# Down projections of a gated MLP: high and low input side by side as 512 moving columns

### What does this kernel compute?

```python
D_MODEL = 1024; SEQ = 256; DEPTH = 2; D_FF = 3 * D_MODEL

def conv_gated_mlp(h, w_up, conv_w, conv_b, w_down):
    u = causal_dwconv(h @ w_up, conv_w, conv_b)
    gate, val = u[..., :D_FF], u[..., D_FF:]
    return (jax.nn.gelu(gate, approximate=True) * val) @ w_down

for l in range(DEPTH):
    ...
    h2 = rmsnorm(x, norm2_g[l]) * (1 + sc2) + sh2
    x = x + gt2 * conv_gated_mlp(h2, ffn_up[l], ffn_conv_w[l], ffn_conv_b[l], ffn_down[l])
return rmsnorm(x, final_g)
```

### What was edited?

The down pieces are taken output pair by output pair: three pieces (all 24 hidden tiles) for output tiles 0 and 1, then for 2 and 3, 4 and 5, 6 and 7, in PSUM banks 5 and 6, 0 and 1, 2 and 3, and 5 and 6 again. `GH` and `GL` become the two halves of one buffer `GHL`. For the first three output pairs a block of high weights meets high and low input as one matmul of 512 columns, in the two halves of a bank; the low weights meet the high input as before, in the first half. The halves are added at the residual, by two VectorE instructions per tile. The last output pair keeps the three matmuls of 256 columns. The residual of an output pair is now added inside VectorE's steps (`DN_ADDS`: in layer 0 in steps 3, 6 and 9, in layer 1 in steps 8, 9 and 10), that of the last pair behind them. In layer 1 the adaLN blocks come one step earlier, and so does their sum (`DN_SUMS`, behind piece 7 and not 8). The loops over down pieces are unrolled on TensorE and in the weight queue.

```diff
--- before.py
+++ after.py
...
     if GA <= k < OU:
         kind, n, k0, _ = UNITS[max(u for u, unit in enumerate(UNITS) if unit[2] <= k)]
         return PAIRS * l + (GA + 2 * n + k - k0 if kind == "gate" else MERGE + n)
+    if DN <= k:
+        q, i = divmod(k - DN, 3)
+        return PAIRS * l + DN + 4 * i + q
     return g
 
 
...
         return [b for u, unit in enumerate(UNITS) if unit[2] == k for b in unit_banks(u)]
     if OU <= k < UP:
         return [k - OU]
+    if DN <= k:
+        return down_banks((k - DN) // 3)
     return [g % 4]
+
+
+def down_banks(q):
+
+    return [[5, 6], [0, 1], [2, 3], [5, 6]][q]
 
 
 def unit_banks(u):
...
     count, out = [0] * 4, []
     for g in range(L * PAIRS):
         out.append(list(count))
-        if not DN <= g % PAIRS < PAIRS - 4:
+        if g % PAIRS < DN:
             for b in banks_of(g):
                 count[b] += 1
     return out
...
 
 DIRECT = (3, 7)
 UP_BLOCKS = [0] * 4 + [1, 0] * 10
-DN_BLOCKS = [[2, 2, 2, 2, 2, 1, 1, 1, 1, 0, 0, 0], [1, 1, 1, 1, 1, 1, 1, 1, 0, 0, 0, 0]]
-DN_SUMS = [{2: 5, 4: 6}, {8: 11}]
+DN_BLOCKS = [[2, 2, 2, 2, 2, 1, 1, 1, 1, 0, 0, 0], [2, 1, 1, 1, 1, 1, 1, 0, 0, 0, 0, 0]]
+DN_SUMS = [{2: 5, 4: 6}, {7: 11}]
+DN_ADDS = [{3: 0, 6: 1, 9: 2}, {8: 0, 9: 1, 10: 2}]
 LOGARITHM = "natural_log"
 LOG_EXP = "natural_log_exp_and_others"
 LEVELS = [M_U2, M_U4, M_U8, M_U16, M_U32]
...
         WLO = nc.alloc_sbuf_tensor_at("WLO", [P, 2, PAIR], F32R, offset=at_k + 16 * S * 4 + SKEW)
         HH = nc.alloc_sbuf_tensor_at("HH", [P, KT, S], F32R, offset=at_y)
         HL = nc.alloc_sbuf_tensor_at("HL", [P, KT, S], F32R, offset=at_tk + 8 * S * 4)
-        GH = nc.alloc_sbuf_tensor_at("GH", [P, FT, S], F32R, offset=at_g)
-        GL = nc.alloc_sbuf_tensor_at("GL", [P, FT, S], F32R, offset=at_r)
+        GHL = nc.alloc_sbuf_tensor_at("GHL", [P, 2, FT, S], F32R, offset=at_g)
+        GH, GL = GHL[:, 0], GHL[:, 1]
 
         OWR = nc.alloc_sbuf_tensor_at("OWR", [P, 2, PAIR], F32R, offset=at_r)
         OWT = nc.alloc_sbuf_tensor_at("OWT", [P, 2, PAIR], F32R, offset=at_tk)
...
...
...
                 for m in range(a, b):
                     if n and m % 2 == 0:
                         act.wait_ge(x_tile, 4 * (n - 1) + m // 2 + 1)
-                    elif n:
-                        g = PAIRS * ((n - 1) // 2) + (OU if n % 2 else PAIRS - 4) + m // 2
+                    elif n % 2:
+                        g = PAIRS * ((n - 1) // 2) + OU + m // 2
                         at = banks_of(g)[0]
                         act.wait_ge(bank_free[at], EMPTIED[g][at] + 1)
+                    elif n:
+                        act.wait_ge(x_odd, 4 * (n // 2 - 1) + m // 2 + 1)
                     A(H[:, m, :], X[:, m, :], ACT.Square).then_inc(x_sq, 1)
                 if b < KT:
                     return
...
                         m = 2 * j + i
                         if m < 6 or m == 7:
                             dve.wait_ge(pair_done, g + 1)
-                        elif g % PAIRS < UP:
+                        else:
                             dve.wait_ge(out_half, l + 1)
-                        else:
-                            dve.wait_ge(half_done, MLP * (l + 1))
                         V.scalar_tensor_tensor(X[:, m, :], residual_ps(g, j, i), scale[:, m:m + 1], X[:, m, :],
                                                ALU.mult, ALU.add).then_inc((x_tile, bank_free[banks_of(g)[0]])[i], 1)
+
+                def residual_down(q):
+
+                    g, scale = PAIRS * l + DN + 3 * q + 2, mod[:, 5 if l == 0 else 11, :]
+                    for t, b in enumerate(down_banks(q)):
+                        m = 2 * q + t
+                        if t:
+                            dve.wait_ge(pair_done, g + 1)
+                        else:
+                            dve.wait_ge(half_done, MLP * l + FT + 3 * q + 3)
+                        if q < 3:
+                            V.scalar_tensor_tensor(X[:, m, :], ps[:, b, 0:S], scale[:, m:m + 1], X[:, m, :], ALU.mult, ALU.add).then_inc(x_main, 1)
+                            dve.wait_ge(x_main, 6 * l + m + 1)
+                        part = ps[:, b, S:2 * S] if q < 3 else ps[:, b, 0:S]
+                        V.scalar_tensor_tensor(X[:, m, :], part, scale[:, m:m + 1], X[:, m, :], ALU.mult, ALU.add).then_inc((x_tile, x_odd)[t], 1)
 
                 g0 = PAIRS * l + UP
 
...
                         low(0, FT + n + 2)
                     if n - 1 in DN_SUMS[l]:
                         mod_vector(DN_SUMS[l][n - 1])
+                    if n in DN_ADDS[l]:
+                        dve.wait_ge(mod_ready, 6 if l == 0 else 12)
+                        residual_down(DN_ADDS[l][n])
                     mod_beside(DN_BLOCKS[l][n])
                 if l == 0:
                     norm_gain(col(1, "n1g", 0, 8), 6)
-                u = 5 if l == 0 else 11
-                dve.wait_ge(mod_ready, u + 1)
-                g1 = PAIRS * l + PAIRS - 4
-                for j in range(4):
-                    residual(g1 + j, j, mod[:, u, :])
+                residual_down(3)
             norm(4, col(0, "fg", 0, 8))
 
 
...
                     product(0, 2, H, h_ready, None, True)
                     product(0, 3, H)
                 else:
+                    pe.wait_ge(x_odd, 4 * l)
                     product(l, 0, H, h_ready)
                     pe.wait_ge(s_v12, 32)
                     for i in range(KT):
...
                         up(i, q)
 
 
-                def down(i, q, first=False):
-                    g = PAIRS * l + DN + q
-                    b = g % 4
-                    if first:
-                        emptied(g, b)
-                    for m in range(2):
-                        pe.wait_ge(lo_ready, i * 8 + (2 * (MLP * l + FT + q) + m + 1))
+                def down(q, i):
+
+                    n = 3 * q + i
+                    g = PAIRS * l + DN + n
+                    for m, b in enumerate(down_banks(q)):
+                        if i == 0 and q in (1, 2):
+                            emptied(g, b)
+                        if i == 0 and q == 3:
+                            pe.wait_ge(x_odd, 4 * l + 1)
+                        pe.wait_ge(lo_ready, 2 * (MLP * l + FT + n) + m + 1)
                         for k in range(KT):
-                            if first and q == 0 and m == 0:
-                                pe.wait_ge(g_ready, FT * l + k + 1)
-                            at = k if first else bass.ds(i * 8 + k, 1)
-                            last = passes(residual_ps(g, q, m), WH[:, q % 2, :], WLO[:, q % 2, :], m * KT + k, GH[:, at, :], GL[:, at, :],
-                                          first and k == 0 and (m == 0 or q == 3), False)
+                            at = KT * i + k
+                            if q == 0 and m == 0:
+                                pe.wait_ge(g_ready, FT * l + at + 1)
+                            w = slice((m * KT + k) * P, (m * KT + k + 1) * P)
+                            start, stop = at == 0, at == FT - 1
+                            if q < 3:
+                                MM(ps[:, b, :], WH[:, n % 2, w], GHL[:, :, at, :], start=start, stop=False, skip_group_check=True)
+                                last = MM(ps[:, b, 0:S], WLO[:, n % 2, w], GH[:, at, :], start=False, stop=stop, skip_group_check=True)
+                            else:
+                                last = passes(ps[:, b, 0:S], WH[:, n % 2, :], WLO[:, n % 2, :], m * KT + k, GH[:, at, :], GL[:, at, :], start, stop)
                         last.then_inc((half_done, pair_done)[m], 1)
 
-                for q in range(4):
-                    down(0, q, True)
-                    if q in DN_SUMS[l]:
-                        mod_sum(DN_SUMS[l][q])
-                pe.wait_ge(g_ready, FT * (l + 1))
-                if l == 0:
-                    for q in range(4):
-                        down(1, q)
-                        if 4 + q in DN_SUMS[l]:
-                            mod_sum(DN_SUMS[l][4 + q])
-                else:
-                    with pe.Fori(1, 2) as i:
-                        for q in range(4):
-                            down(i, q)
-                for q in range(4):
-                    down(2, q)
-                    if 8 + q in DN_SUMS[l]:
-                        mod_sum(DN_SUMS[l][8 + q])
+                for n in range(MLP - FT):
+                    down(n // 3, n % 3)
+                    if n in DN_SUMS[l]:
+                        mod_sum(DN_SUMS[l][n])
                 if l == 0:
                     norm_with_sum(2, 7)
                 else:
```

More of the change, by code:

```diff
@@ L452, in trunk_kernel @@
                                            sem("shift_of_first_pairs"))
+        x_main, x_odd = sem("residual_first_part"), sem("residual_odd_tile")
         x_tile, out_half = sem("residual_first_tile"), sem("out_first_tile")
@@ L536, in _ @@
                         rotated_rows(l, k - AT - 4)
-                with sp.Fori(1, (PAIRS - UP) // 4) as i:
```

(5 more changed lines are left out.)

### What does the profiler show before the change?

One profiled execution on the slowest core, in us unless ns is written; L12 is line 12 of the kernel. 1 busy time (PEld: TensorE's weight loads), 2 busy tenths in 40 slices (PEclk: granted clock), 3 DMA queues, 4 the chain that ended last, 5 costly groups with the idle time before them and its releaser, 6 DMA issues.

```text
span 1114.1 us, 24347 instructions
## 1 busy us (share of the span) xinstructions
PE 1096.3 (98%) x10172; PEld 1006.3 (90%) x10172; DVE 839.7 (75%) x1245; ACT 582.3 (52%) x894; POOL 125.6 (11%) x142
## 2 busy tenths in 40 slices
PE   8999999999999999999999999999999999999997
PEld 7889987888789999999989999888887999999997
DVE  4798998665478798987758899957545878888763
ACT  2266577622275666663455575772226556666533
POOL 0100000146002000001110000003530010000001
PEclk8999999999999999999999999999999999999999
DMA  9946555444145566668845546351513465555551
GB/s 379 340 161 224 175 193 210 153 153 154 60 168 227 189 241 230 230 241 288 313 153 190 189 158 231 151 208 59 212 56 151 161 256 189 188 185 183 216 209 38
DMA packets 41464, 214.88 MB, mean 193 GB/s; under 512 B 7936, under 2 KB 8320, under 8 KB 22048
## 3 DMA queue, kind: packets, MB, share of 16 engines
q1 hardware_dynamic: 29856, 171.65, 41.9%
q0 software_dynamic: 11520, 41.95, 10.5%
HBM read 212.01 MB, written 1.05 MB: 191 GB/s over the span
## 4 chain that ended last, share of the span: by engine, by line
PE 95%; DVE 2%; ACT 2%; issue 1%; DMA 0%; DVEq 0%; ACTq 0%
PE ps L1780 17%; PE ps L1778 17%; PE ps L1779 17%; PE ps L1967 6%; PE ps L1969 6%; PE ps L1973 6%; PE ps L1798 5%; PE ps L2078 5%; PE ps L1737 1%; PE ps L2252 1%; PE ps L1755 1%; PE ps L2069 1%; PE ps L2056 1%; PE ps L1994 1%; PE ps L1924 1%
## 5 line engine op out<-in xcount | busy, mean ns | idle before, releaser
L963 ACT ACTIVATE WH<-ring 128x1024 fp32r<-128x1024 f32 x144 | 151.9, 1060 | 164.6 <-PE ps L1780 157.4
L1628 DVE TENSOR_TENSOR WLO<-ring,WH 128x1024 fp32r<-128x1024 f32 x144 | 175.7, 1233 | 70.0 <-ACT WH L963 70.0
L1780 PE MATMUL ps<-HH,WLO 128*128 128x256 f32 x736 | 208.1, 283 | 0.0
L1779 PE MATMUL ps<-HL,WH 128*128 128x256 f32 x736 | 206.6, 281 | 0.0
L1778 PE MATMUL ps<-HH,WH 128*128 128x256 f32 x736 | 205.0, 279 | 0.0
L1780 PEld LDWEIGHTS ps<-HH,WLO 128*128 128x128 f32 x736 | 138.7, 188 | 0.0
L1778 PEld LDWEIGHTS ps<-HH,WH 128*128 128x128 f32 x736 | 138.5, 188 | 0.0
L1779 PEld LDWEIGHTS ps<-HL,WH 128*128 128x128 f32 x736 | 138.0, 188 | 0.0
L561 POOL DMA_DIRECT2D mring<-wmod_dram x80 | 43.2, 540 | 759.4 <-DVE macc L1113 447.6
L1780 PE MATMUL ps<-GH,WLO 128*128 128x256 f32 x384 | 108.3, 282 | 0.0
L1778 PE MATMUL ps<-GH,WH 128*128 128x256 f32 x384 | 108.2, 282 | 0.0
(11 more groups left out here) (403 smaller groups left out, 2592.7 us busy)
## 6 DMA issues: line engine op xcount, KB each, us to landing
ring<-wmain_dram SPq DMA_DIRECT2D x150, 1024.0 KB, 4.9
mring<-wmod_dram POOLq DMA_DIRECT2D x80, 512.0 KB, 5.0
G<-wmod_dram SPq DMA_DIRECT2D x3, 1024.0 KB, 9.7
R<-wmod_dram SPq DMA_DIRECT2D x3, 1024.0 KB, 17.5
TK<-wmod_dram SPq DMA_DIRECT2D x2, 1024.0 KB, 20.7
X<-x_t_dram SPq DMA_DIRECT2D x1, 1024.0 KB, 5.2
y_dram<-H SPq DMA_DIRECT2D x4, 256.0 KB, 2.2
SW<-small_dram SPq DMA_DIRECT2D x1, 512.0 KB, 13.8
```

The costliest lines, as they stand in the source:

```text
L963: A(WH[:, n % 2, part], ring[:, b, part], ACT.Copy).then_inc(hi_ready, 1)
L1628: V.tensor_tensor(WLO[:, n % 2, part], ring[:, b, part], WH[:, n % 2, part].bitcast(F32), ALU.subtract).then_inc(lo_ready, 1)
L1779: MM(out, w_high[:, at], low, start=False, stop=False, skip_group_check=True)
L1780: return MM(out, w_low[:, at], high, start=False, stop=stop, skip_group_check=True)
```

### How fast was the old version?

| | before |
|---|---|
| time, median of three runs (lowest to highest) | 1112.46 us (1112.19 to 1114.2) |
| span of the profiled execution | 1114.1 us |
| TensorE matmul busy | 1096.3 us (98%) |
| VectorE busy | 839.7 us (75%) |
| ScalarE busy | 582.3 us (52%) |
| chain that ended last | PE 95%, DVE 2%, ACT 2%, issue 1% |
| `ps<-GH,WH`, 128x256, x384 | 108.2 us, 281 ns of one |
| `ps<-GL,WH`, 128x256, x384 | 107.9 us, 281 ns of one |
| `ps<-GH,WLO`, 128x256, x384 | 108.3 us, 282 ns of one |

### What happened to the run time?

Run time went up by 0.56%.

The changed kernel took 1119.72 us in the median of four runs (1118.12 to 1121.56), the kernel before 1112.53 us beside them (1112.19 to 1114.2): ratio 1.0056, 95% interval 1.003 to 1.0081. It is slower, by 0.3 to 0.6% or about 4 to 6 us, and both intervals lie above 1.

What follows compares the result with a forecast made beforehand. TensorE, on 95% of the chain that ended last, was taken to set the end: 1112.5 - 1.2 (matmul pace) + 4.5 (new wait) + 1 (lowered clock) = 1116.8 us, range 1113.8 to 1119.5.

Steps and rivals of the forecast that it cites:

- The wait: Layer 1, ahead of piece 9: TensorE waits for copy, subtraction, gate vector and four additions, with handovers about 4.5 us.
- layer 0, where the addition comes at step 3, would not stall: Layer 0's down stage: the additions come long before the bank is reused, so TensorE should have no new wait.
- The pace of the matmuls: Down stages: two 256-column matmuls take 236 ns, one of 512 columns 231; about 4 ns saved 288 times, 1.2 us.
- What stays the same: Rest of the kernel: six more additions a layer run beside TensorE, the tail is as it was; no term for it.
- The clock behind the wait: Layer 1, after the pause: the clock may fall to 0.50, two microseconds of work at half speed costing 1 us more.
- The sum: Whole kernel: 1112.5 - 1.2 + 4.5 + 1 = 1116.8 us; chance of slower 0.78.
- The range: Whole kernel: 1113.8 to 1119.5 us around the forecast of 1116.8 us.

### Why was the prediction right, and where it was off?

The main cause of the measured outcome is one wait of TensorE in layer 1. The last output pair uses PSUM banks 5 and 6 again and must wait until VectorE has added the first pair to the residual. VectorE's program puts that addition behind the subtraction of the low weights two pieces ahead (a piece is 1 MB of weights, and there are twelve, 0 to 11), and that subtraction can't begin before TensorE is done with the piece just finished. So TensorE idles for 4.43 us, 4.71 us from start to start, and its granted clock is then 0.50 for 3 to 3.5 us of work. With the additions put ahead of that subtraction, and nothing else changed, the wait was gone, and the kernel took 1111.54 us against 1113.6 of the kernel before (ratio 0.9987), where the changed kernel took 1116.64 against 1113.48 (1.0033); the last down stage, from its first matmul's start to its last one's, shrank from 74.8 us to 68.5.

- **The wait (right).** It was forecast at about 4.5 us from the copy (1.06 us), the subtraction (1.23) and four additions (1.66 to 2.0). The trace has 4.43 us idle, released by the fourth addition. That layer 0, where the addition comes at step 3, would not stall held too: its stage got 0.9 us shorter. A wait of the same kind put alone into the kernel before made it 0.76% slower (1121.65 us against 1113.48), so the loss needs nothing else of the change.
- **The pace of the matmuls, 512 columns once in place of 256 twice (mechanism right, size off).** Only the distance of starts counts, not the 281 or 393 ns that one matmul lasts, and the weight loads saved had been hidden. The term was 1.2 us (4 ns on 288 blocks). The kernel with the wait removed was traced with wide and with narrow matmuls: the two down stages are 0.9 and 1.0 us shorter with wide ones, 1.9 us together, 6 to 7 ns a block. The times show no gain, 1111.54 us with wide and 1111.34 with narrow ones. A block of a wide and a narrow matmul takes 347 ns and not the 349 that the sum of the two rows, 231 and 118, gave. The Trainium skill, TensorE: Matmul & The Clock Gate, section "Wait — 56ns, not 53.3ns?", has a start-to-start distance of columns over the clock plus about 2.5 ns for each matmul; by that estimate one matmul less saves 2.5 ns, 0.7 us on 288 blocks. The direction agrees, the traces have more than twice that; the distances themselves would be 109 and 216 ns by the same estimate, where the rows have 118 and 231, so here the rows decide.
- **What stays the same (not quite).** The prediction put everything outside the down stages at nothing. In the token mixing TensorE waited 1.07 to 2.35 us ahead of one 64x64 matmul in the four traces with wide down matmuls, and 0.43 us or less in the three with narrow ones. Without a fall of the clock the two token mixings took 0.6 us and 0.4 to 0.8 us more. The cause is open.
- **The clock behind the wait (mechanism right, size low).** I put in 1 us, from a stretch early in the kernel that I read as sparse small matmuls. That reading was wrong: in that row TensorE is busy 1.99 of 2.00 us with six matmuls of 256 columns, so it shows the 0.50 level and no pause, and TensorE had not waited since its first wait, which ended at 4.44 us. The two microseconds of slow work had no row behind them either, so that the size came near is partly luck. With the wait kept but filled with 36 matmuls that nobody reads, the granted clock stayed at 1.00 and the last down stage was 73.3 us and not 74.8: the term is 1.5 us in the stage (1.3 by the changed kernel's second trace, 74.6). The Trainium skill, TensorE: Matmul & The Clock Gate, section "What's actually happening", says that the idle level is 1.2 GHz and the busy one 2.4 GHz, switched by how busy TensorE has been; the rows agree, 0.50 and 1.00, and nothing between lasts.
- **The sum.** Minus 1.2, plus 4.5, plus 1 gave +4.3 us; the down stages have minus 1.9, plus 4.6 (4.71 less one usual distance of 0.12), plus 1.6 (by the distances of starts behind the wait), again +4.3: that the sum agrees is luck, as errors of 0.6 and 0.7 us cancel. The series of twelve executions has a ratio of 1.0033, which is 3.7 us.
- **The range (missed by the first median).** The median of the first four executions, 1119.72 us, is 0.2 us above the range's high end, 1119.5; by the ratio to the kernel before measured beside it, 1.0056, it is 1118.7, inside. Three executions of the kernel before, within 2 us, were all that was known then. Later, 17 of them spread over 10 us, from 1110.3 to 1120.29, and twelve of the changed one over 7.8. This scatter goes with the mean granted clock: the changed kernel took 1115.16 to 1116.78 us at 0.994 or more and 1118.73 to 1122.96 at 0.991 or less. A range must hold it also where every term of the sum is right.

### What carries over to other kernels?

When a buffer or bank gets a second owner, look for the instruction that frees it in its engine's program order, and ask what stands ahead of it and whom that waits for: here the freeing addition had been ready to run for microseconds, but stood behind work that only the waiting engine could release. Moving it ahead of that work in VectorE's order turned a loss of about 4 us in the down stages into a gain of 2.0 there, and the whole kernel from 1116.64 us to 1111.54 (in two series, beside which the kernel before took 1113.48 and 1113.6). Price a pause of TensorE of this length as the pause plus the half clock behind it: 1.3 to 1.6 us here, and 4.2 us in the one kernel where a string of one-column matmuls came first. And compare the stages that a change leaves alone as well: a gain of 1.9 us in the down stages came with a longer token mixing, and did not show in the time.

### What did the runs show of the hardware that I had not expected?

- The half clock behind a pause of TensorE lasted very differently: 3.1 and 3.5 us of work in the two traces of the changed kernel (1.3 to 1.6 us lost), where 256-column matmuls came first, and some 10 us, with 4.2 us lost, where sixteen one-column matmuls came first. There the clock fell in the pause, about 3 us behind its start (at 1084 us; the pause began at 1081.3); in the changed kernel's first trace only 0.6 us after work had begun again, 5 us behind the pause's start. Whether the one-column matmuls prolong the low clock, or the moment of its fall does, was not tried. The Trainium skill, TensorE: Matmul & The Clock Gate, section "What's actually happening", says that the number of slow matmuls at a kernel's start differs from run to run of one kernel. Behind this pause the two traces of the changed kernel differ too, with 16 slow matmuls and 14, which agrees.
- The clock also falls without such a pause, in some executions and not in others: in the first part of layer 1, behind sixteen one-column matmuls, two of 256 columns and a wait of 0.41 us, three of seven traces have a stretch at 0.50 and take 80.6 us, the other four 78.9 or 79.0.
- Distances of starts taken from two stages do not quite add up in a mix: a block of one 512-column and one 256-column matmul takes 347 ns, where 231 and 118, measured among their like, add to 349.
- The pair of additions on one tile, main half and low half, shows the cost of a dependence within VectorE: the dependent one, which waits for the first by a semaphore, starts 0.51 to 0.52 us after it, an independent one 0.40 us after.
